# Order of one weight load, and the split of 56 gate units around a tile loop, in a hybrid decoder step on eight cores

## The edit

`U_K[H]` is queued ahead of the third gate unit and behind the first two. Four gate units move from the tile loop to the early row (24 early, 32 late). Eight tiles instead of ten have three units behind them, four instead of three have two, and four instead of three have none. One place list of the late units begins a tile sooner.

```diff
-UNITS_AFTER = 10 * (3,) + 3 * (2,) + 3 * (0,)
+UNITS_AFTER = 8 * (3,) + 4 * (2,) + 4 * (0,)
 N_EARLY = N_GATE - sum(UNITS_AFTER)
...
-LATE_RAW = ((0, (1, ZE0, QT0, GT0)), (1, (1, ZE0, ZZ0, QT0, GT0)), (6, (1, ZE0, ZZ0, X0, GT0)), (8, (1, ZE0, ZZ0, X0)),
+LATE_RAW = ((0, (1, ZE0, QT0, GT0)), (1, (1, ZE0, ZZ0, QT0, GT0)), (6, (1, ZE0, ZZ0, X0, GT0)), (7, (1, ZE0, ZZ0, X0)),
             (9, (1, ZE0, X0, X1)), (11, (1, X0, X1)))
...
-AHEAD = {U_K[H]: (U_GATE, U_GATE + 1, U_GATE + 2)}
-QUEUE = [v for u in range(UNITS) if not U_GATE <= u < U_GATE + 3 for v in (*AHEAD.get(u, ()), u)]
+AHEAD = {U_K[H]: (U_GATE, U_GATE + 1)}
+QUEUE = [v for u in range(UNITS) if not U_GATE <= u < U_GATE + 2 for v in (*AHEAD.get(u, ()), u)]
```

## The computation

```python
# h = x + W_out( sig(x_n W_gr) * P_ret(GN(Ret(x_n)) * silu(g_ret)) + sig(x_n W_gs) * P_sb(SB(x_n) * silu(g_sb)) )
def prompt_layer(x, norm_gain, w_in, ...):                       # sample_layer: the same with a state and a cache
    xn = rmsnorm(x, norm_gain)
    rq, rk, rv, rg, sq, sk, sv, sg, gr, gs = jnp.split(xn @ w_in, cuts, axis=-1)
    ...                                                          # retention and stick-breaking attention
    h = merge_out(x, o_ret, rg, o_sb, sg, gr, gs, ...)

def merge_out(x, o_ret, g_ret, o_sb, g_sb, gate_r, gate_s, ...):
    ret_branch = groupnorm(o_ret) * gain * jax.nn.silu(g_ret)    # 2048 gate columns
    sb_branch = o_sb * jax.nn.silu(g_sb)                         # 1024
    merged = jax.nn.sigmoid(gate_r) * (ret_branch @ w_ret_proj) + jax.nn.sigmoid(gate_s) * (sb_branch @ w_sb_proj)
    return x + merged @ w_out                                    # gate_r and gate_s: 2048 each
```

## Where the time went without the edit

| what | value |
|---|---|
| median of 3 timed runs | 774.29 us (773.92 to 860.93) |
| the profiled execution's own time | 774.61 us |
| its span (slowest core; the others from 759.7) | 772.8 us |
| PE, DVE, ACT busy | 738.8 (96%), 513.7 (66%), 397.5 (51%) us |
| HBM read, mean over the span | 188.97 MB, 248 GB/s |
| chain that ended last | PE 79%, DMA 10%, DVE 5%, ACT 3% |

### One profiled run, no edit

One profiled execution on the slowest core, in us unless ns is written; L12 is line 12 of the kernel. 1 busy time (PEld: TensorE's weight loads), 2 busy tenths in 40 slices (PEclk: granted clock), 3 DMA queues, 4 the chain that ended last, 5 costly groups with the idle time before them and its releaser, 6 DMA issues.

```text
span 772.8 us, 10396 instructions; the slowest of 8 cores (759.7 to 772.8 us)
## 1 busy us (share of the span) xinstructions
PE 738.8 (96%) x4340; PEld 574.9 (74%) x4340; DVE 513.7 (66%) x513; ACT 397.5 (51%) x366; POOL 30.8 (4%) x48
## 2 busy tenths in 40 slices
PE   8989999999999969989999999999999998899996
PEld 7949877779999958555776777778999873566663
DVE  3978786751124536887587776654369963999986
ACT  4852355421121304666478876767346522567664
POOL 0300000030000100000000000000000000000000
PEclk9998999996998879999999999999999999899999
DMA  8995685666330524999678685657989879799991
GB/s 255 329 340 193 218 271 171 219 191 219 136 117 1 218 109 139 338 333 346 215 275 306 238 326 218 234 192 254 330 284 333 297 243 351 254 328 298 358 385 71
DMA packets 28643, 192.01 MB, mean 248 GB/s; under 512 B 3492, under 2 KB 4260, under 8 KB 6236
## 3 DMA queue, kind: packets, MB, share of 16 engines
q1 hardware_dynamic: 25800, 181.58, 67.8%
q10 hardware_dynamic: 1612, 5.57, 2.3%
q0 software_dynamic: 1184, 4.20, 1.6%
HBM read 188.97 MB, written 2.36 MB: 248 GB/s over the span
## 4 chain that ended last, share of the span: by engine, by line
PE 79%; DMA 10%; DVE 5%; ACT 3%; DVEq 1%; issue 1%; SPq 0%; ACTq 0%
PE PS L544 10%; PE PS L540 10%; PE PS L541 10%; PE PS L563 8%; PE PS L873 8%; DMA RAW<-w_all 7%; PE PS L649 4%; PE PS L636 4%; PE PS L887 4%; PE PS L567 3%; DVE LOW L1289 3%; PE PS L945 2%; PE PS L946 2%; DMA XT<-xt 2%; PE PS L949 2%; PE PS L527 2%
## 5 line engine op out<-in xcount | busy, mean ns | idle before, releaser
L1289 DVE TENSOR_TENSOR LOW<-RAW,HIGH 128x2048 fp32r<-128x2048 f32 x140 | 316.6, 2289 | 72.9 <-ACT HIGH L1023 71.1
L1023 ACT ACTIVATE HIGH<-RAW 128x2048 fp32r<-128x2048 f32 x140 | 265.8, 1914 | 180.3 <-PE PS L567 49.9
L540 PE MATMUL PS<-HIGH,OWNH 128*72 128x512 f32 x312 | 123.3, 395 | 2.1 <-ACT HIGH L1023 1.8
L541 PE MATMUL PS<-HIGH,OWNL 128*72 128x512 f32 x312 | 122.8, 393 | 0.0
L544 PE MATMUL PS<-LOW,OWNH 128*72 128x512 f32 x312 | 85.3, 395 | 3.1 <-DVE LOW L1289 3.1
L544 PEld LDWEIGHTS PS<-LOW,OWNH 128*72 128x72 f32 x312 | 43.3, 141 | 34.0 <-DVE LOW L1289 7.7
L540 PEld LDWEIGHTS PS<-HIGH,OWNH 128*72 128x72 f32 x312 | 44.1, 141 | 30.2 <-issue 2.1
L541 PEld LDWEIGHTS PS<-HIGH,OWNL 128*72 128x72 f32 x312 | 44.1, 141 | 25.9
L563 PE MATMUL PS<-XGH,HIGH 128*128 128x260 f32 x224 | 49.9, 307 | 9.3 <-ACT HIGH L1023 7.5
L563 PE MATMUL PS<-XGL,HIGH 128*128 128x260 f32 x224 | 48.6, 301 | 0.0
L563 PEld LDWEIGHTS PS<-XGH,HIGH 128*128 128x128 f32 x224 | 38.6, 211 | 10.0 <-ACT HIGH L1023 7.7
(11 more groups left out here) (247 smaller groups left out, 1143.1 us busy)
## 6 DMA issues: line engine op xcount, KB each, us to landing
RAW<-w_all SPq DMA_DIRECT2D x160, 1024.0 KB, 8.9
XN<-xn SPq DMA_DIRECT2D x4, 1024.0 KB, 8.2
XT<-xt SPq DMA_DIRECT2D x3, 1040.0 KB, 17.7
RAW<-w_own SPq DMA_DIRECT2D x3, 1024.0 KB, 7.6
XT<-xt SPq DMA_DIRECT2D x2, 520.0 KB, 10.1
DEC<-decay_tab ACTq DMA_DIRECT2D x1, 1024.0 KB, 11.2
ST<-state SPq DMA_DIRECT2D x1, 1024.0 KB, 10.0
state_new<-ST ACTq DMA_DIRECT2D x1, 1024.0 KB
```

Of the source, the lines that this page charges most:

```text
L540: pe.matmul(bank[0:OWN, :], high[:, k0 + j, :], wh[:, cols], start=first and j == 0, stop=False)
L541: pe.matmul(bank[0:OWN, :], low[:, k0 + j, :], wh[:, cols], start=False, stop=False)
L1023: act.activation(high_part(n)[:, :], RAW[SLOT[u]][:, :], ACT.Copy).then_inc(S["hi_made"], 1)
L1289: dve.tensor_tensor(LOW[slot][:, :], RAW[slot][:, :], high_part(n)[:, :].bitcast(F32), ALU.subtract)\
```

## Forecast, written ahead of the run

The prediction took the DMA to bound the early stage and TensorE the tile loop. It summed 774.3 - 7.5 - 2.1 + 1.2 + 0.3 = 766.2 us, with 762.5 to 771 to hold it 8 times in 10.

## Timing with the edit

The kernel now needs 1.1% less time.

| what | before | after |
|---|---|---|
| median of 10 timed runs each | 774.66 us | 768.77 us |
| ratio, after to before | | 0.989, 95% interval 0.9859 to 0.9921 |
| profiled execution's own time | 774.61 | 765.51 us |
| its span, slowest core | 772.8 | 763.7 us |
| spans of all cores, profiled execution | 759.7 to 772.8 | 750.8 to 763.7 us |

The ratio leaves out executions in which one die ran at a lower clock; the medians don't, so the ratio is the number to go by. It says 8.5 us (774.66 x 0.011), give or take 2.4.

What follows compares the result with a forecast made beforehand.

Steps and rivals of the forecast that it cites:

- the price of a queue served in order: In front of `keys(H)`: queued ahead, `U_K[H]` is issued at about 264.5 us and the whole 7.5 us wait goes.
- the slow start of `keys(H)`: The 64 high products of `keys(H)` took 9.79 us against 7.66 before; expected to go too, saving 2.1 us.
- The gain wasn't eaten behind the front: Gate loads behind `keys(H)` wait for it too, so the DMA stream moves forward with TensorE and the gain stays.
- moving four gate units from the tile loop to the early row: Early row at 3.06 us a unit, tile loop at 2.77; four moved units cost 1.2 us more.
- the 0.3 us of wait for ScalarE: End of the tile loop: a fourth bare tile leaves ScalarE room, with perhaps 0.3 us of wait.
- a reserve: Own value unit's load, queued ahead, would be copied by 273.5 us, before TensorE is done with key unit 7 at 276.
- The feared other side: Extra early loads run the DMA dry, bare tiles wait for ScalarE: some 3 us per moved unit, about 778 us.

## Review

### Why the prediction was right, and where a term was off

**The main cause is the order of one load.** In the kernel before, TensorE stood idle for 7.5 us in front of `keys(H)`, the products with the core's own value unit `U_K[H]`. The prediction took that wait to be the price of a queue served in order: the unit's place was free when key unit 6 was done, at 264.46 us, but its load was issued at 276.36, behind the third gate unit, which waited for key unit 7. The runs bear it out. With only that order changed the kernel took 0.9887 of the time before (0.9845 to 0.9929), as much as with the whole change on the same chip (0.9886, 0.9855 to 0.9916). The stretch that holds the wait, from the scores against the cached keys to the last high product of `keys(H)`, went from 44.6 to 35.0 us by the median of eight cores. The DMA engines themselves had room: from 264.5 to 276 us they were busy 0.01 of the time, and it was SyncE's queue that stood still. "DMA: Bandwidth & Descriptors" of the Trainium skill, in its section on the anatomy of one DMA, says that DMA engines don't wait on semaphores, and that such a wait happens on the issuing sequencer before dispatch. By that rule a load behind a waiting one isn't issued at all, and the trace agrees: the third gate unit was issued at 275.99 and the own value unit at 276.36, with nothing in between.

**The clock was a second saving behind the same wait.** The prediction put 2.1 us on the slow start of `keys(H)` (64 high products in 9.79 us against 7.66) and expected it to go with the wait, without naming its cause. The products take 7.73 us in the changed kernel, on every core. That this was TensorE's clock was shown on the kernel before, with the wait left in and filled with 32 products of ones: the granted clock stayed at 1.00 (2.4 GHz) where it had been 0.50 to 0.60 (at or near 1.2 GHz) until 290 us, and the products took 7.91 us. That kernel took 0.9983 of the time before (0.9967 to 1.0). "TensorE: Matmul & The Clock Gate" of the Trainium skill, in its Part 1, calls the throttled state the default and says that activity releases it. This trace agrees at that wait: 0.59 in the idle stretch, 1.00 again from 290 us. Ahead of key unit 6 the clock fell too, while the rows have TensorE fully busy (last section).

**The gain wasn't eaten behind the front.** From the high products of `keys(H)` to the products with the cached values, the stretch with the early gate units, it took 70.6 us before and 70.4 with only the queue's order changed, though the DMA is full there: the gate loads behind wait for `keys(H)`, so they moved forward with it.

**The split costs about 1 us and brings nothing.** The prediction charged 1.2 us for moving four gate units from the tile loop to the early row, four units at 3.06 us each on a full DMA instead of 2.77 us on TensorE. With the split alone changed, the early stage grew by 12.0 us (3.0 us a unit) and the loop shrank by 11.1 (2.77 a unit): 0.9 us, by medians of eight cores whose early stages scatter by about 3 us. The kernel with the split alone took 1.0009 of the time before (0.9988 to 1.0031), which neither shows nor excludes it; the cost rests on the stages. "HBM Reference" of the Trainium skill, in its specifications, states about 358 GB/s for each core of a pair that share a memory; the stage's 334 to 343 GB/s, on the slowest cores, lie somewhat below it.

**The step that missed** is the 0.3 us of wait for ScalarE that the prediction allowed behind a fourth bare tile (a tile of the loop without gate units behind it). There is no such new wait: the loop's last four tiles keep TensorE busy for 16.80 of 16.80 us with ScalarE busy 8.84, and the wait of 1.1 us for ScalarE between the loop and the value stage was there with three bare tiles already, on all eight cores. The load was also faster than foreseen (5.0 us from its issue at 263.41 to the copy, not 6.9 as at its later time before), which only added to a reserve. The saving by the forecast's terms is 7.5 + 2.1 - 1.2 - 0.3 = 8.1 us, and by the measured stages 9.6 - 0.9 - 0 = 8.7 us; the times say 8.5, give or take 2.4. That the forecast of 766.2 us stands so close to 766.1 (774.66 x 0.989) is luck: the interval is far wider, and the errors of the terms lie within it. The feared other side, the full DMA run dry and the bare tiles waiting, didn't come about: TensorE idles 2.8 us in the early stage against 3.1 before.

### What to carry to other kernels

When an engine waits for a load, read when the load was issued and not only how long it took. If it was issued the moment an unrelated buffer came free, suspect the entry ahead of it in the same queue; swapping the two showed no cost here. Price such a wait with the slow products behind it, 1.9 us on top of 7.5 here. Work moved between a stage bound by the DMA and one bound by TensorE is worth only the difference of the two paces, here 0.2 to 0.3 us a unit.

### What the runs showed of the hardware that was not expected

TensorE's clock also fell, in all these kernels, where the rows have TensorE fully busy. In the kernel before, the scores against the cached keys (32 products of 128x128 by 8 columns, two matmuls in the trace for each) run just ahead of key unit 6. The stretches of that kernel, same columns: the scores, then the first microseconds of key unit 6.

```profile
241.00:250.70 9.70, 9.70 (x66) 9.70 (x64) 2.44 (x6) 0.00 (x0) 0.00 (x0) 0.71 0.00 0
250.70:254.00 3.30, 3.30 (x16) 3.30 (x16) 0.42 (x1) 2.58 (x3) 2.35 (x3) 0.50 0.31 82
254.00:257.00 3.00, 3.00 (x22) 3.00 (x22) 0.00 (x0) 2.92 (x3) 1.42 (x2) 0.79 1.00 347
257.00:260.60 3.60, 3.60 (x33) 3.60 (x32) 1.89 (x1) 1.64 (x2) 0.00 (x0) 1.00 1.00 410
```

The granted clock was 1.00 from 225 to 241 us; it then goes to 0.71, 0.50, 0.79 and back to 1.00. The ends of matmuls are modelled in a trace, so a busy share of 1 is no proof of steady work. The 64 high products of key unit 6 take 9.18 to 10.40 us on the eight cores of the kernel after, against 7.66 for key unit 7. That is another 1.5 to 2.7 us, still in the kernel. That the narrow products cause it was read from the order of events and not tried.

With 32 products of ones (128x128 by 128 columns) put into the wait, core 4 was idle for only 1.65 us before the unit came, and its clock stayed at 1.00 throughout.
